# Retention heads: two gate groups issued inside the attention, norms tile by tile, transposes spread over the output

## The edit

Per head, the last two gate groups, (2, 2) and (2, 3), are issued after the attention products of chunks 0 and 1, into banks 2 and 3 in place of 0 and 1; ScalarE copies them out and takes the tanh of tiles 2 and 3 between its copies of `cross`. VectorE takes mean and variance of each tile right after its chunk, GpSimd one root for each tile, and VectorE gates the tile before (t - 1) at the end of chunk t; only tile 3 is gated after the loop. TensorE transposes tiles `TP` and 0 ahead of the output's products, and each further tile after the products of the tile two places earlier. Waits are added that keep the banks apart. `HEAD_LINKS` counts VectorE's chained steps in a head.

```diff
@@ -56,7 +56,7 @@
 W_SSM = W_PEER[0] + 4
 W_GLU = W_SSM + 2
 GELU_A, GELU_C = 0.044715, 0.7978845608028654
-HEAD_LINKS = 21
+HEAD_LINKS = 27
 FINAL = 2 * LAYERS
 
 TURN = [0, 1, 2, 4, 5]
@@ -70,6 +70,7 @@
 HEAD_PLACE = {group: n for n, group in enumerate(HEAD_ORDER)}
 PARTS_BEFORE = {0: 0, 3: 1, 10: 2}
 HEAD_GROUPS = 3 * TILES
+GATES_LATE = HEAD_PLACE[2, 2]
 SSM_ORDER = [(0, 0), (0, 1), (0, 2), (0, 3), (1, 0), (0, TP), (1, 1), (1, TP), (1, 2), (1, 3)]
 PARTS_SSM = ADA_BLOCKS + 3 * HEADS
 PARTS_GLU = PARTS_SSM + 2
@@ -1309,14 +1310,14 @@
                     pool.wait_ge(os_ps, head * NS + NS)
                     pool.sem_inc(issued, 1)
                     load_state(head + 1, 1)
-                pool.wait_ge(head_var, 2 * head + 1)
-                pool.tensor_tensor(rstd[:, TP:], var[:, TP:], mhalf[:, TP:], ALU.pow).then_inc(head_rstd, 1)
+                for i in range(TILES):
+                    t = (i - 1) % TILES
+                    pool.wait_ge(head_var, TILES * head + i + 1)
+                    pool.tensor_tensor(rstd[:, t:t + 1], var[:, t:t + 1], mhalf[:, t:t + 1], ALU.pow).then_inc(head_rstd, 1)
                 pool.wait_ge(state_done, head * TP + TP)
                 pool.sem_inc(issued, 1)
                 pool.dma_start(ret_prompt[0, 0].rearrange("e (c p) v -> p e c v", p=P)[:, bass.ds(head, 1)],
                                state.unsqueeze(1)).then_inc(state_st, 16)
-                pool.wait_ge(head_var, 2 * head + 2)
-                pool.tensor_tensor(rstd[:, 0:TP], var[:, 0:TP], mhalf[:, 0:TP], ALU.pow).then_inc(head_rstd, 1)
                 pool.wait_ge(state_st, head * 16 + 16)
                 pool.sem_inc(state_free, 1)
 
@@ -1485,13 +1486,15 @@
             def head_act(head):
 
                 act.wait_ge(y_done, head * 2 * TILES + 1)
-                for n, (j, t) in enumerate(HEAD_ORDER):
+
+                def evict(n):
+                    j, t = HEAD_ORDER[n]
                     rows = ROWS[t]
                     if n in PARTS_BEFORE:
                         act.wait_ge(part_ps, head * 3 + PARTS_BEFORE[n] + 1)
                         act.activation(head_sums, ps[:, 5, :], ACT.Copy).then_inc(part_done, 1)
                     act.wait_ge(proj_ps, head * HEAD_GROUPS + n + 1)
-                    bank = 6 if t == TP else (TP * j + t) % 2
+                    bank = 6 if t == TP else (TP * j + t) % 2 + (2 if n >= GATES_LATE else 0)
                     act.activation(proj[0:rows, t, j * BW:(j + 1) * BW], ps[0:rows, bank, :], ACT.Copy)\
                        .then_inc(proj_done, 1)
                     if (j, t) == (1, TP):
@@ -1499,21 +1502,30 @@
                         act.activation(qz[:, :, ::NS + 1], ps[:, 7, 0:2 * NS].rearrange("p (c r) -> p c r", c=2), ACT.Copy)\
                            .then_inc(qk_done, 1)
 
+                def gate_tanh(t, rows):
+                    act.wait_ge(proj_done, head * HEAD_GROUPS + HEAD_PLACE[2, t] + 1)
+                    act.activation(sil[0:rows, t], proj[0:rows, t, 2 * BW:3 * BW], ACT.Tanh, scale=0.5).then_inc(g_tanh, 1)
+
+                for n in range(GATES_LATE):
+                    evict(n)
                 act.wait_ge(rot_done, head * TILES + TILES)
-                act.wait_ge(proj_done, head * 3 * TILES + 3 * TILES)
-                act.activation(sil[0:NS, TP], proj[0:NS, TP, 2 * BW:3 * BW], ACT.Tanh, scale=0.5).then_inc(g_tanh, 1)
+                gate_tanh(TP, NS)
                 for t in range(TP):
                     act.wait_ge(qk_ps, head * TILES + (t + 2))
                     act.activation(qkT[:, t], ps[:, 5 + t % 2, :].rearrange("p (c r) -> p c r", c=4), ACT.Copy)\
                        .then_inc(qk_done, 1)
-                for t in range(TP):
-                    act.activation(sil[:, t], proj[:, t, 2 * BW:3 * BW], ACT.Tanh, scale=0.5).then_inc(g_tanh, 1)
+                gate_tanh(0, P)
+                gate_tanh(1, P)
 
                 for t in range(1, TP):
+                    if GATES_LATE + t - 1 < HEAD_GROUPS:
+                        evict(GATES_LATE + t - 1)
                     act.wait_ge(cross_ps, head * (TP - 1) + t)
                     if t >= 3:
                         act.wait_ge(o_done, head * TP + (t - 1))
                     act.activation(cross[:, t % 2], ps[:, 6, :], ACT.Copy, scale=cols[:, 0:1]).then_inc(cross_done, 1)
+                    if t < 3:
+                        gate_tanh(t + 1, P)
                 for n in range(TILES):
                     t = (n - 1) % TILES
                     rows = ROWS[t]
@@ -1734,12 +1746,13 @@
                         sample_parts(5, block_rows(k % 2))
                     if n >= 2:
                         pe.wait_ge(proj_done, head * HEAD_GROUPS + n - 1)
+                    bank = (TP * j + t) % 2 + (2 if n >= GATES_LATE else 0)
                     if t == TP:
                         pe.wait_ge(part_done, head * 3 + ADA_BLOCKS + j + 1)
                         mm = sample_sum(6, head_sums)
                     else:
                         for c in range(KC):
-                            mm = pe.matmul(ps[:, (TP * j + t) % 2, :], hT[:, c, t * P:(t + 1) * P], block_rows(j % 2)[:, c, :],
+                            mm = pe.matmul(ps[:, bank, :], hT[:, c, t * P:(t + 1) * P], block_rows(j % 2)[:, c, :],
                                            start=(c == 0), stop=(c == KC - 1))
                     mm.then_inc(proj_ps, 1)
 
@@ -1781,10 +1794,9 @@
                     if b + 1 < NS:
                         outer(b + 1)
                     state_out(b)
-                for n in range(HEAD_PLACE[0, 3] + NS, HEAD_GROUPS):
-                    group(n)
 
                 pe.wait_ge(rot_done, head * TILES + TILES)
+                pe.wait_ge(proj_done, head * HEAD_GROUPS + HEAD_PLACE[2, TP] + 1)
                 pe.sem_inc(issued, 1)
                 for t in range(TP):
                     if t >= 2:
@@ -1795,7 +1807,7 @@
                     mm.then_inc(qk_ps, 1)
                 pe.wait_ge(qk_done, head * TILES + TILES)
                 pe.wait_ge(kt_done, head + 1)
-                pe.wait_ge(proj_done, head * 3 * TILES + 3 * TILES)
+                pe.wait_ge(proj_done, head * HEAD_GROUPS + GATES_LATE)
                 for t in range(TP):
                     if t:
                         pe.wait_ge(att_done, head * TP + t)
@@ -1817,6 +1829,8 @@
                     pe.wait_ge(att_done, head * TP + (t + 1))
                     pe.matmul(ps[:, 5, :], att[:, t % 2], proj[:, t, BW:2 * BW], start=True, stop=True)\
                       .then_inc(o_ps, 1)
+                    if GATES_LATE + t < HEAD_GROUPS:
+                        group(GATES_LATE + t)
 
                 rows_out = w[:, 1, :].rearrange("p (k n) -> p k n", k=4)
 
@@ -1825,6 +1839,10 @@
                     pe.wait_ge(og_done, head * TILES + n + 1)
                     if n >= 2:
                         pe.wait_ge(oT_done, head * TILES + n - 1)
+                    if n == 1:
+                        pe.wait_ge(cross_done, head * (TP - 1) + TP - 1)
+                    if n == 2:
+                        pe.wait_ge(o_done, head * TP + TP)
                     pe.sem_inc(issued, 1)
                     for c in range(4):
                         mm = pe.transpose(ps[:, 5 + n % 2 if n else 4, c * P:c * P + rows], o[0:rows, t, c * P:(c + 1) * P],
@@ -1843,11 +1861,14 @@
                         mm.then_inc(y_ps, 1)
 
                 transpose_o(TP, NS)
-                for t in range(TP):
-                    transpose_o(t, P)
+                transpose_o(0, P)
                 pe.wait_ge(w_ld[1], head * 64 + 32 * (W_HEADS // 2 + 2))
+                pe.wait_ge(state_done, head * TP + TP)
+                pe.wait_ge(proj_done, head * HEAD_GROUPS + HEAD_GROUPS)
                 for i, t in enumerate(LAST_FIRST):
                     output(t, ROWS[t])
+                    if i + 2 < TILES:
+                        transpose_o(LAST_FIRST[i + 2], P)
                     if last and i >= 2:
                         transposes(1, i - 2)
                 if last:
@@ -2084,17 +2105,14 @@
                         dve.tensor_copy(o[:, t], ps[:, 5, :]).then_inc(o_done, 1)
                     dve.wait_ge(state_done, head * TP + (t + 1))
                     dve.wait_ge(o_done, head * TP + (t + 1))
-                    ins = dve.bn_stats(stats[:, t], o[:, t])
-                    if t == 0:
-                        dve.wait_ge(head_rstd, 2 * head + 1)
-                        dve.wait_ge(g_tanh, head * TILES + 1)
-                        gate_output(TP, NS)
-
-                mean_and_variance(ins, 0, TP, P)
-                dve.wait_ge(head_rstd, 2 * head + 2)
+                    mean_and_variance(dve.bn_stats(stats[:, t], o[:, t]), t, t + 1, P)
+                    dve.wait_ge(head_rstd, TILES * head + t + 1)
+                    dve.wait_ge(g_tanh, head * TILES + t + 1)
+                    gate_output((t - 1) % TILES, ROWS[(t - 1) % TILES])
+
```

(4 more changed lines are left out.)

## What the kernel has to compute

```python
def step(s, qkv):                      # chunks of 128 tokens
    qc, kc, vc = qkv
    att = jnp.einsum('bhid,bhjd->bhij', qc, kc) * dmask
    o = jnp.einsum('bhij,bhjv->bhiv', att, vc) + jnp.einsum('bhid,bhdv->bhiv', qc, s) * cross
    s = s * chunk_decay + jnp.einsum('bhjd,bhjv->bhdv', kc * tail, vc)
    return s, o

def retention_mixer(h, pos, s0, w_in, w_out):    # 4 heads, DK = 256, DV = 512, D = 1024
    q, k, v, g = jnp.split(h @ w_in, [nq, 2 * nq, 2 * nq + nv], axis=-1)
    q, k = rotary(q, pos), rotary(k, pos) * (RET_DK ** -0.5)
    o, s = retention_scan(q, k, v, s0)
    mu = jnp.mean(o, axis=-1, keepdims=True)
    var = jnp.mean(jnp.square(o - mu), axis=-1, keepdims=True)
    o = (o - mu) * lax.rsqrt(var + EPS)
    return (jax.nn.silu(g) * o) @ w_out, s
```

## The kernel as it stood

| | before |
|---|---|
| median of 3 runs | 4340.7 us (4339.54 to 4341.15) |
| profiled execution | 4343.53 us, its span 4342.0 us |
| TensorE (PE) busy | 3477.0 us, 80% |
| VectorE (DVE) busy | 2466.6 us, 57% |
| GpSimd (POOL) busy | 2091.6 us, 48% |
| ScalarE (ACT) busy | 688.6 us, 16% |
| TensorE's mean granted clock | 0.944 |
| chain that ended last | PE 32%, DMA 23%, POOL 19%, DVE 15%, issue 8% |

### One profiled run, no edit

The page is one execution under the profiler, slowest core; times in us unless marked ns, Lnnn a source line. Parts: engine busy times, 40 slices in busy tenths (PEclk is TensorE's granted clock), DMA queues, the critical chain, the costliest instruction groups (busy, mean ns, idle before and its releaser), DMA issues.

```text
span 4342.0 us, 31227 instructions
## 1 busy us (share of the span) xinstructions
PE 3477.0 (80%) x9454; PEld 1403.5 (32%) x9454; DVE 2466.6 (57%) x5878; ACT 688.6 (16%) x1660; POOL 2091.6 (48%) x2201
## 2 busy tenths in 40 slices
PE   6898999999777777776877874997777777777777
PEld 1333333335322222222322343454222232232222
DVE  3314242333966677687764448139766676778643
ACT  2201101011111111111211132110111111111111
POOL 1110100001677776777776500005777767777765
PEclk8799999999899999999999987998999999999999
DMA  9831313222899999999999825318999999999998
GB/s 335 277 116 49 130 58 117 73 87 105 325 409 410 409 409 396 399 409 403 396 407 409 317 54 97 109 43 312 409 409 409 409 396 401 409 401 396 409 409 323
DMA packets 405204, 1285.44 MB, mean 296 GB/s; under 512 B 49550, under 2 KB 73262, under 8 KB 404015
## 3 DMA queue, kind: packets, MB, share of 16 engines
q0 software_dynamic: 309312, 1126.31, 66.3%
q1 hardware_dynamic: 95560, 155.13, 11.3%
q10 hardware_dynamic: 180, 2.18, 0.1%
HBM read 1254.67 MB, written 28.79 MB: 296 GB/s over the span
## 4 chain that ended last, share of the span: by engine, by line
PE 32%; DMA 23%; POOL 19%; DVE 15%; issue 8%; ACT 2%; SPq 1%; POOLq 0%; DVEq 0%; ACTq 0%
DMA w<-in_peer_u_dram,arena 12%; POOL arena L1335 10%; DMA arena<-in_peer_v_dram,arena 10%; POOL w L1335 9%; PE ps L1742 8%; PE ps L1919 4%; DVE w L2284 3%; PE ps L1841 3%; DVE arena L2284 3%; PE ps L1888 3%; PE ps L798 3%; DMA w<-in_w_ada_dram 2%; PE ps L1761 1%; PE ps L1770 1%; PE ps L690 1%
## 5 line engine op out<-in xcount | busy, mean ns | idle before, releaser
L1919 PE MATMUL ps<-arena 128*128 128x512 f32 x3944 | 1947.0, 623 | 639.6 <-DMA arena<-in_peer_v_dram,arena 550.8
L2284 DVE CUSTOM_DVE_ANT_0 w<-w,ps 128x1024 f32<-128x1024 f32 x896 | 1090.1, 1218 | 697.7 <-DMA w<-in_peer_u_dram,arena 696.1
L1919 PEld LDWEIGHTS ps<-arena 128*128 128x128 f32 x3944 | 693.2, 192 | 1868.8 <-DMA arena<-in_peer_v_dram,arena 1213.7
L1335 POOL DMA_INDIRECT arena<-in_peer_v_dram,arena x1040 | 995.2, 957 | 431.1 <-issue 251.9
L1335 POOL DMA_INDIRECT w<-in_peer_u_dram,arena x912 | 865.7, 949 | 280.2 <-issue 238.9
L1573 ACT ACTIVATE arena<-ident,arena 128x128 f32<-128x128 f32 x986 | 377.2, 398 | 1613.4 <-PE ps L1919 1588.6
L1742 PE MATMUL ps<-w,hT 128*128 128x512 f32 x768 | 345.0, 603 | 0.0
L1888 PE MATMUL ps<-hT,w 128*128 128x512 f32 x512 | 275.7, 631 | 1.5 <-ACT hT L1415 1.5
L1296 POOL DMA_DIRECT2D out_dram<-arena x32 | 23.4, 730 | 520.8 <-DVE arena L2053 376.8
L1335 POOL DMA_INDIRECT arena<-in_peer_u_dram,arena x128 | 125.1, 977 | 222.2 <-DVE arena L2216 122.3
L1742 PEld LDWEIGHTS ps<-w,hT 128*128 128x128 f32 x768 | 143.7, 192 | 202.9 <-issue 199.4
(11 more groups left out here) (312 smaller groups left out, 2951.4 us busy)
## 6 DMA issues: line engine op xcount, KB each, us to landing
w<-in_w_ada_dram SPq DMA_DIRECT2D x32, 1024.0 KB, 11.6
w<-in_ret_w_in_dram SPq DMA_DIRECT2D x24, 1024.0 KB, 7.2
out_dram<-arena POOLq DMA_DIRECT2D x36, 512.0 KB, 3.3
arena<-in_peer_v_dram,arena POOLq DMA_INDIRECT x1040, 10.7
x<-in_w_ada_dram SPq DMA_DIRECT2D x16, 1024.0 KB, 11.6
arena<-in_state_ret_dram POOLq DMA_DIRECT2D x32, 512.0 KB, 5.0
w<-in_peer_w_q_dram SPq DMA_DIRECT2D x16, 1024.0 KB, 7.3
w<-in_peer_u_dram,arena POOLq DMA_INDIRECT x912, 11.1
```

The source lines that it names most:

```text
L1335: pool.indirect_dma_start(ring[:, slot, :], None, table, bass.IndirectOffsetOnAxis(ap=index, axis=0)).then_inc(landed_sem[slot], 16)
L1919: mm = pe.matmul(ps[:, bank + half, :], diag[:, n % DIAGS], v_ring[:, n % RING, half * BW:(half + 1) * BW], start=(n % NE == 0), stop=(n % ...
L2284: dve.tensor_tensor_reduce(row, row, h_ps, 1.0, 0.0, ALU.mult, ALU.add, acts[:, j % 2, s:s + 1]).then_inc(u_used, 1)
```

## On the chip

Change in run time: -1.1%.

The changed kernel took 4292.44 us (median of 4 runs, 4290.09 to 4297.78) against 4340.92 us before (4 runs, 4339.54 to 4342.6). The ratio is 0.989, 95% interval 0.9873 to 0.9907: 1.1% less, 48.5 us by the medians. The profiled execution took 4290.44 us, its span is 4288.9 us against 4342.0 us.

A forecast was written before the change was run, and what follows sets the result against it. TensorE was taken to set the pace in the four retention heads. Savings of 8.8 us (stretch), 0.5 us (state wait) and 0.7 us (output) made 10 us a head, 40 us in four: 4301 us, 8 in 10 between 4291 and 4312.

The forecast's parts named there:

- The moved groups, under which VectorE was to norm and gate: In each head's attention: VectorE norms and gates tiles 0 and 1 while TensorE runs the two moved gate groups.
- The stretch: Between a head's last attention product and first output product: 12.7 us before, 12.7 - 3.9 = 8.8 us saved.
- The transposes were put at 2.4 us: Transposes and the end of the last product stay of the 4.63 us, taken as 2.4 us at 2.4 GHz.
- The 1.5 us added for waits: Allowance per head: gating of tile 1, three passes of about 0.68 us, now stands before the last mask.
- the wait for the state: In a head's attention, TensorE's 0.8 us wait in three products before the state is used shrinks by about 0.5 us.
- The output's clock: A head's output, 35.70 us for 80 products at clock 0.97, gives back about 0.7 us without idle ahead.
- 40 us in four: The four retention heads each gain the same 10 us, 40 us together.
- The strongest way to a slower kernel: Clock falls to 1.2 GHz in the attention; moved groups cost 14 us more a head, 4357 us; chance of slower 0.02.
- That the gain would arrive whole: At the kernel's end: the expert layer begins on the last head's output, so the whole 40 us should arrive.

## Afterwards

### Why the prediction was right

I had forecast 4301 us with a range of 4291 to 4312 us. The kernel took 4292.4 us, inside and near the lower end. 40 us were expected, 48.5 us came. That the time fell into the range is in part luck: with the last head's shortfall mended by moving one transpose (below), the kernel took 4287.6 us, which lies below the range.

- **The main cause.** TensorE no longer waits for VectorE's norm and gating before the output. In the first head the stretch from the last attention product to the first output product went from 12.75 us to 0.93 us; the three transposes that left it cost 1.5 us inside the output. That is 10.3 us of the first head's 12.7 us. Undone one at a time, and by each kernel's ratio to the kernel before (the changed one 0.989), the parts cost: roots and gating at once again 29 us (4324.8 us, 0.9956); the gating alone put after the last chunk 24 us (4318.0 us, 0.9946); all transposes ahead of the output again 10 us (4306.9 us, 0.9914); the gate groups ahead of the attention again nothing that can be measured (4293.9 us, 0.9885). So gating tile by tile and spreading the transposes over the output are enough for the whole gain; either part alone, without the moved groups, was not measured.
- **The moved groups, under which VectorE was to norm and gate.** This step was not needed. With the groups ahead of the attention and the rest of the change kept, a chunk of the attention took 5.37 us, against 5.38 us before the change, and the kernel 4293.9 us: VectorE's work of a chunk, with the norm and the gating in it, is no longer than a chunk was.
- **The stretch, forecast to give 8.8 us a head.** Right in kind; it gave 10.3 us. The transposes were put at 2.4 us at the full clock and measured 2.4 us (0.93 + 0.59 + 0.44 + 0.44). The 1.5 us added for waits were too much: none is left in that stretch, and the mask behind the gating of tile 1 costs the attention 0.5 us ahead of its last product. (The three passes of a gating, all put at 0.68 us, took 0.54, 0.68 and 0.69 us.) Two small gains of the attention's own, at its start and before the states, more than pay for it (for the latter 0.5 us were forecast, and the wait for the state fell from 0.8 to 0.4 us); with all three the first head's attention is 0.95 us shorter, 22.77 us before and 35.56 - 13.74 = 21.82 us without the two groups' own time.
- **The output's clock, forecast to give back 0.7 us a head.** Too small. It was sized on the first head, whose output had a clock of 0.97. In the first head the output fell from 35.67 to 34.45 us, leaving out the transposes it took up, 1.2 us. In the second and third heads before the change it took 37.04 and 36.88 us, so 2.6 and 2.4 us came back.
- **A term that was missing: the attention's clock.** Before the change the attention of heads 2 to 4 ran at a granted clock of 0.92 to 0.93, and only the first head, from which I took the numbers, had 1.00. In the changed kernel the second head's attention has 1.00. Four matmuls of the state's first products went from 3.29 to 1.72 us there, and from 2.98 and 2.95 to 1.72 us in the third and fourth heads. With the output's clock this is why head 2 gained 15.6 us and not 12.7 us; the third gained 13.7 us, as its groups ahead of the attention became 1.5 us longer (last section). The windows of the attention of heads 2, 3 and 4 in the kernel before, and of head 2 in the new one (window, length, busy time of TensorE, its weight loads, VectorE, ScalarE and GpSimd, granted clock, DMA share, GB/s; the first two end some 1.7 us ahead of the attention's end, so only their clocks are to be compared):

```profile
523.80:546.50 22.70, 20.22 (x65) 10.45 (x64) 10.50 (x18) 7.40 (x13) 0.00 (x0) 0.92 0.29 92
722.09:744.90 22.81, 20.33 (x65) 10.69 (x64) 10.51 (x18) 7.40 (x13) 0.00 (x0) 0.93 0.41 141
920.10:944.25 24.15, 22.20 (x70) 11.12 (x69) 11.38 (x20) 7.40 (x13) 0.00 (x0) 0.93 0.24 87
```

```profile
495.00:530.58 35.58, 33.95 (x102) 16.33 (x102) 18.27 (x36) 7.50 (x13) 3.19 (x5) 1.00 0.24 74
```

- **"40 us in four", the same gain for each head.** This step failed for the last head, which gained 6.2 us. There TensorE interleaves the transposes of the next norm with the output. With the transposes of `o` spread, ScalarE's copy of tile 3 came at 922.21 us, and the squares of the next norm stood behind it in ScalarE's program order, though their first input had been ready since 908.9 us. TensorE waited 5.3 us for them, and its clock fell. The waits of TensorE in the last head (who waited for whom: us in total, times, longest), after:

```profile
PE ps L1644 <- DVE h L1991: 10.0, 2, 5.3
```

The kernel before has one such wait of 4.7 us, at the last tile:

```profile
PE ps L1632 <- DVE h L1970: 4.7, 1, 4.7
```

With the transpose of tile 3 put one place earlier in the last head alone, the wait was gone, that head took 185.7 us in place of 193.3 us, and the kernel 4287.6 us. The Trainium skill, page "TensorE: Matmul & The Clock Gate", section "Architectural detail: the array is 16× 32×32, not 1× 128×128", says that ScalarE's queue is strictly first in, first out. The trace agrees: the squares started at 922.80 us, right behind the copy that ended there.
- **The strongest way to a slower kernel**, that the clock falls during the attention and takes the moved groups with it, did not happen: each of the two groups took 6.87 us in the attention, at the full clock. With the groups moved and nothing else (4329.2 us) the attention even lost its slow part.
- **The end of the kernel.** That the gain would arrive whole held: the heads gave 48.1 us and the medians differ by 48.5 us.

Errors of opposite sign thus lie in the sum. The waits were 0.5 us a head and not 1.5 us. Outside the stretch the full clock gave about 9 us in the first three heads (1.2, 2.6 and 2.4 us in the output, 1.6 and 1.3 us in the attention), where 2.1 us had been forecast. Against that stand the last head, which gave only 6 of 10 us, and the 1.5 us lost in the third.

### What to carry to other kernels

Where an engine ends a loop with a pass over all tiles (statistics, root, gating) and the next stage starts on tile 0, do each tile's pass one step behind the loop, and let the next stage's small products go in two tiles ahead: here that took a wait of 6 us, and the slow clock behind it, out of each of four heads. Look at each copy of a loop by itself: the last head had other work between the same products, and spreading the transposes put ScalarE's copy of the last one ahead of work on which TensorE waited. Before moving large products to fill a wait, see how long the other engine's chain is against this one's: at 5.37 against 5.38 us for a chunk it fitted without them.

### What the runs showed of the hardware that I had not expected

- A wait costs more than its length. Behind a wait of 5.3 us the granted clock was 0.78 on average from 928.0 to 937.4 us (1.2 GHz for part of it, 2.4 GHz for the rest), and 16 output matmuls took 8.89 us in place of 6.87 us. Behind waits of 4.4 and 6.1 us in the first head (gating after the loop, roots at once) the first 16 took 8.99 and 8.01 us in place of 6.96 us, so the extra cost did not grow with the wait. The Trainium skill, page "TensorE: Matmul & The Clock Gate", section "What's actually happening", says that the throttled state is the default and that activity releases it; the trace agrees as far as these rows go.
- The clock also fell where the waits were short. At the start of the attention the kernel before waited about 1.7 us in two pieces, between short transposes; in heads 2 to 4 its next four products took 3.29, 2.98 and 2.95 us in place of 1.72 us, in the first head not. The waits alone don't decide it: with the gate groups put back ahead of the attention and the rest of the change kept, they were about as long (0.80 and 0.77 us in the first head), and the same products took 1.73 us in all four heads.
- A gain in one place came with a dip in another. The granted clock in the first 45 us of the heads:

| | head 1 | head 2 | head 3 | head 4 |
|---|---|---|---|---|
| before | 0.92 | 0.96 | 1.00 | 1.00 |
| changed kernel | 0.91 | 0.96 | 0.96 | 0.96 |
| gate groups ahead of the attention | 0.89 | 0.96 | 1.00 | 1.00 |
| gate groups moved, nothing else | 0.91 | 1.00 | 1.00 | 1.00 |

Where it is 0.96, one group of 16 matmuls takes 8.76 us in place of 7.06 us (so in the second head of the kernel before), 1.7 us. In the changed kernel that dip is in heads 3 and 4 as well, 1.5 us each. With the groups moved on top of the rest, 1.3 us a head are gained in the attention and 1.5 us are lost in each of two more heads. The kernel with the groups ahead of the attention had two deeper dips in its turn, in a group of its first head (10.06 us against 8.76 us) and behind the wait in its last head (9.92 us against 8.89 us). Together this gives the heads' differences of 2.8, 1.5, -0.1 and 0.8 us, 5.0 us in one pair of profiled executions; between the medians, of 4292.4 and 4293.9 us, nothing clear of their noise is left. Moved alone, the groups gained 12 us: about 4 us of that is the slow part of the attention, which ended in heads 2 to 4 (and which gating tile by tile ends as well), and 1.7 us the dip of the second head. Why a dip comes in one head and not in another was not found out.
